# One decoder layer on one core: the output columns of the 64-row tile as two halves side by side, queries and keys in 384-column chunks, gates in three column tiles

## The diff under test

Tile 8 has 64 rows, so its results take only the lower 64 of the 128 PSUM partitions. In five projections (`project_u`, the values, both halves of `project_out`, the shared expert's gate and up, the shared expert's down) its output columns are split: the left half goes to partitions 0 to 63 and the right half to partitions 64 to 127, by `both_halves`, in half as many columns. ScalarE then empties each in two copies; for `project_out` the second half goes through a new buffer `mix_s`, and ScalarE empties both before the squares of L2014. Queries and keys run in chunks of 384, 384 and 320 columns in place of 512, 512 and 64. The forget gates of the three chunks go to three column tiles of one slot (partitions 0, 32 and 64), with VectorE copying them out before it adds the bias.

```diff
--- before.py
+++ after.py
@@ -328,6 +328,7 @@
         sq_o = arena(8704, DA)
+        mix_s = arena(5376, D, parts=NS)
         sq_x1 = arena(4352, D)
@@ -397,7 +398,7 @@
         sq_junk2 = y_buf[:, 0, :]
-        CHUNKS = [(0, 512), (512, 1024), (1024, T)]
+        CHUNKS = [(0, 384), (384, 768), (768, T)]
         ATT = [(i, h) for h in range(H) for i in range(8)]
@@ -589,13 +590,22 @@
+            def both_halves(s_, k, last, lhs, rhs):
+
+                for i in range(2):
+                    ins = pe.matmul(s_[NS * i:NS * (i + 1), 0:rhs[i].shape[-1]], lhs, rhs[i], start=(k == 0), stop=(k == last))
+                return ins
+
             def project_u(t):
...
                 for k in range(KD):
-                    ins = pe.matmul(slot[2 + t % 2][0:rows(t), :], tile_of(hT, t, k), w_u[:, k, :], start=(k == 0), stop=(k == KD - 1))
+                    if t == 8:
+                        ins = both_halves(slot[2], k, KD - 1, tile_of(hT, t, k), [w_u[:, k, 0:256], w_u[:, k, 256:512]])
+                    else:
+                        ins = pe.matmul(slot[2 + t % 2], tile_of(hT, t, k), w_u[:, k, :], start=(k == 0), stop=(k == KD - 1))
                 full(ins, ("U", t))
@@ -713,16 +723,20 @@
                         full(ins, ("QK"[w], n, j))
-            for n, (c0, c1) in enumerate(CHUNKS):
-                fill(pe, ("F", n), 4 + n % 2)
-                for k in range(KD):
-                    ins = pe.matmul(slot[4 + n % 2][0:H, 0:c1 - c0], w_q[:, k, 3 * DA:3 * DA + H], hT[:, k, c0:c1], start=(k == 0), stop=(k == KD - 1))
-                full(ins, ("F", n))
+            fill(pe, "F", 4)
+            for k in range(KD):
+                for n, (c0, c1) in enumerate(CHUNKS):
+                    ins = pe.matmul(slot[4][LANE * n:LANE * n + H, 0:c1 - c0], w_q[:, k, 3 * DA:3 * DA + H], hT[:, k, c0:c1], start=(k == 0), stop=(k == KD - 1))
+            full(ins, "F")
             slots.wait_empty(pe, ("K", 2, 3))
...
                 for k in range(KD):
-                    ins = pe.matmul(slot[2 + t % 2][0:rows(t), :], hT[:, k, t * P:t * P + rows(t)], w_q[:, k, 2 * DA:3 * DA], start=(k == 0), stop=(k == KD - 1))
+                    w_v = w_q[:, k, 2 * DA:3 * DA]
+                    if t == 8:
+                        ins = both_halves(slot[2], k, KD - 1, hT[:, k, SEQ:T], [w_v[:, 0:256], w_v[:, 256:512]])
+                    else:
+                        ins = pe.matmul(slot[2 + t % 2], hT[:, k, t * P:(t + 1) * P], w_v, start=(k == 0), stop=(k == KD - 1))
                 full(ins, ("V", t))
@@ -890,6 +904,13 @@
                 fill(pe, ("W", t, half), half)
+                if t == 8:
+                    for k in range(KA):
+                        lhs = tile_of(oT, t, k) if half else ysT[:, k, SEQ:T]
+                        w_k = w_out[:, half * KA + k, :]
+                        ins = both_halves(slot[half], k, KA - 1, lhs, [w_k[:, 0:512], w_k[:, 512:1024]])
+                    full(ins, ("W", t, half))
+                    return
                 for n in range(2):
@@ -929,7 +950,10 @@
                 for k in range(KD):
-                    ins = pe.matmul(slot[2 + t % 2][0:rows(t), :], h2T[:, k, t * P:t * P + rows(t)], sh_gu[:, k, :], start=(k == 0), stop=(k == KD - 1))
+                    if t == 8:
+                        ins = both_halves(slot[2], k, KD - 1, h2T[:, k, SEQ:T], [sh_gu[:, k, 0:FE], sh_gu[:, k, FE:]])
+                    else:
+                        ins = pe.matmul(slot[2 + t % 2], h2T[:, k, t * P:(t + 1) * P], sh_gu[:, k, :], start=(k == 0), stop=(k == KD - 1))
                 full(ins, ("GS", t))
@@ -955,6 +979,11 @@
                 fill(pe, ("YS2", t), t % 2)
+                if t == 8:
+                    for k in range(2):
+                        ins = both_halves(slot[0], k, 1, hTs[:, k, 0:NS], [sh_d[:, k, 0:512], sh_d[:, k, 512:1024]])
+                    full(ins, ("YS2", t))
+                    return
                 for n in range(2):
@@ -1394,11 +1423,12 @@
             dve.wait_ge(ld["fgate"], 16)
+            full(dve, "F")
             for n, (c0, c1) in enumerate(CHUNKS):
-                full(dve, ("F", n))
-                empty(ts(lf_a[:, c0:c1], slot[4 + n % 2][0:H, 0:c1 - c0], b_fg[0:H, 0:1], None, ALU.add), ("F", n))
-            slots.wait_empty(dve, ("F", 2))
-            slots.wait_empty(dve, ("F", 1))
+                ins = cp(lf_a[:, c0:c1], slot[4][LANE * n:LANE * n + H, 0:c1 - c0])
+            empty(ins, "F")
+            slots.wait_empty(dve, "F")
+            dlink(ts(lf_a, lf_a, b_fg[0:H, 0:1], None, ALU.add))
             dlink(stt(lf, lf_a, -1.0, lf_a, ALU.mult, ALU.max))
@@ -1535,10 +1565,14 @@
                 slots.wait_empty(dve, ("W", t, 0))
-                full(dve, ("W", t, 1))
-                ins = tt(mix, mix, slot[1][0:m, :], ALU.add)
-                empty(ins, ("W", t, 1))
-                slots.wait_empty(dve, ("W", t, 1))
+                if t < 8:
+                    full(dve, ("W", t, 1))
+                    ins = tt(mix, mix, slot[1], ALU.add)
+                    empty(ins, ("W", t, 1))
+                    slots.wait_empty(dve, ("W", t, 1))
+                else:
+                    slots.wait_empty(dve, ("W", t, 1))
+                    dlink(stt(mix, mix, rstd_y[0:m, t:t + 1], mix_s, ALU.mult, ALU.add))
                 dlink(tt(mix, mix, gate_rows[0:m, int(t == 8), :], ALU.mult))
@@ -1839,7 +1873,8 @@
                 else:
-                    empty(f(u_s, src[0:NS, :], ACT.Copy), ("U", t))
+                    f(u_s[:, 0:256], src[0:NS, 0:256], ACT.Copy)
+                    empty(f(u_s[:, 256:512], src[NS:P, 0:256], ACT.Copy), ("U", t))
@@ -1911,7 +1946,11 @@
                 full(act, ("V", t))
-                empty(f(v[0:rows(t), t, :], slot[2 + t % 2][0:rows(t), :], ACT.Copy), ("V", t))
+                if t == 8:
+                    f(v[0:NS, 8, 0:256], slot[2][0:NS, 0:256], ACT.Copy)
+                    empty(f(v[0:NS, 8, 256:512], slot[2][NS:P, 0:256], ACT.Copy), ("V", t))
+                else:
+                    empty(f(v[:, t, :], slot[2 + t % 2], ACT.Copy), ("V", t))
@@ -2005,7 +2044,13 @@
                     act.wait_ge(x1_ready, t - 1)
-                empty(f(h2_tok[0:m, t % 2, :], slot[0][0:m, :], ACT.Copy, scale=rstd_y[0:m, t:t + 1]), ("W", t, 0))
+                if t < 8:
+                    empty(f(h2_tok[:, t % 2, :], slot[0], ACT.Copy, scale=rstd_y[:, t:t + 1]), ("W", t, 0))
+            f(h2_tok[0:NS, 0, 0:512], slot[0][0:NS, 0:512], ACT.Copy)
+            empty(f(h2_tok[0:NS, 0, 512:1024], slot[0][NS:P, 0:512], ACT.Copy), ("W", 8, 0))
+            full(act, ("W", 8, 1))
+            f(mix_s[:, 0:512], slot[1][0:NS, 0:512], ACT.Copy)
+            empty(f(mix_s[:, 512:1024], slot[1][NS:P, 0:512], ACT.Copy), ("W", 8, 1))
             for t in range(NT):
@@ -2045,7 +2090,8 @@
                 alink(f(sh_g[0:m, t % 2, :], slot[2 + t % 2][0:m, 0:FE], ACT.Silu))
-                f(sh_u[t % 2][0:m, :], slot[2 + t % 2][0:m, FE:2 * FE], ACT.Copy).then_inc(sh_gu_out, 1)
+                src = slot[2][NS:P, 0:FE] if t == 8 else slot[2 + t % 2][:, FE:2 * FE]
+                f(sh_u[t % 2][0:m, :], src, ACT.Copy).then_inc(sh_gu_out, 1)
                 act.wait_ge(sh_gu_out, t + 1)
@@ -2055,7 +2101,11 @@
                     act.wait_ge(stored_ys[t % 2], 16 * (t // 2))
-                ins = f(y_buf[0:m, t % 2, :], slot[t % 2][0:m, :], ACT.Copy)
+                if t == 8:
+                    f(y_buf[0:NS, 0, 0:512], slot[0][0:NS, 0:512], ACT.Copy)
+                    ins = f(y_buf[0:NS, 0, 512:1024], slot[0][NS:P, 0:512], ACT.Copy)
+                else:
+                    ins = f(y_buf[:, t % 2, :], slot[t % 2], ACT.Copy)
                 ins.then_inc(ys2_ready, 1)
...
                 act.sem_inc(slots.drained[t % 2], 1)
```

## The program it belongs to

```python
def _hybrid_mixer(h, past, w_in, b_fgate, ...):
    proj = h @ w_in                        # 1024 -> 512 (u) + 512 (q) + 512 (k) + 512 (v) + 8 (gates)
    u = proj[..., :D_SSM]
    q = proj[..., D_SSM:D_SSM + D_ATTN]
    k = proj[..., D_SSM + D_ATTN:D_SSM + 2 * D_ATTN]
    v = proj[..., D_SSM + 2 * D_ATTN:D_SSM + 3 * D_ATTN]
    logf = jax.nn.log_sigmoid(proj[..., D_SSM + 3 * D_ATTN:] + b_fgate)
    y_ssm = ...                            # S5 scan of u, gelu, gated by y_ssm @ w_glu
    o = ...                                # forgetting attention of q, k, v, logf
    merged = jnp.concatenate([_rmsnorm(y_ssm, g_ssm_out), _rmsnorm(o, g_attn_out)], axis=-1)
    return merged @ w_out, ...

def _block(x, c, past, ...):
    x = x + gt1 * mix
    h = _norm_modulate(x, g_norm2, sh2, sc2)
    shared = (silu(h @ w_sg) * (h @ w_su)) @ w_sd        # 1024 -> 256 -> 1024
    routed = ...                           # 6 of 64 experts for each token
    return x + gt2 * (routed + shared)
```

## Where the time went without the edit

| | before |
|---|---|
| median of 3 runs | 1995.32 us (1990.93 to 1997.58) |
| span of the profiled execution | 1993.4 us |
| TensorE matmul (PE) busy | 1785.3 us, 90% |
| TensorE weight load (PEld) busy | 928.9 us, 47% |
| VectorE (DVE) busy | 851.3 us, 43% |
| ScalarE (ACT) busy | 453.2 us, 23% |
| queries and keys, L714, 296 to 427 us | PE 129.36 of 131.00 us, granted clock 0.97 |
| output projection, L896, 811 to 950 us | PE 131.32 of 139.00 us, granted clock 0.97 |
| second norm, 950 to 1032 us | PE 60.17 of 82.00 us, granted clock 0.76 |
| shared expert and routing, 1032 to 1145 us | PE 94.65 of 113.00 us, granted clock 0.89 |
| rounds over the experts, 1145 to 1918 us | PE 771.64 of 773.00 us, DMA share 0.98 |

### Profiler output for the unedited kernel

The page is one execution under the profiler, slowest core; times in us unless marked ns, Lnnn a source line. Parts: engine busy times, 40 slices in busy tenths (PEclk is TensorE's granted clock), DMA queues, the critical chain, the costliest instruction groups (busy, mean ns, idle before and its releaser), DMA issues.

```text
span 1993.4 us, 25248 instructions
## 1 busy us (share of the span) xinstructions
PE 1785.3 (90%) x8920; PEld 928.9 (47%) x8920; DVE 851.3 (43%) x2392; ACT 453.2 (23%) x860; POOL 218.2 (11%) x183
## 2 busy tenths in 40 slices
PE   3898689999888877799778899999999999999985
PEld 1466554544455554455563344444444444444442
DVE  4885710013465563122353343344444344443338
ACT  1223131100354442301441111111111111111122
POOL 0000010000100003100000112222222222222210
PEclk8899689999898898799878899999999999999988
DMA  7861230001010037400045399999999999999666
GB/s 271 355 217 24 76 148 0 1 0 74 19 44 1 1 101 281 161 0 0 33 163 137 141 396 363 379 373 375 379 376 379 377 375 337 369 380 380 172 181 245
DMA packets 108584, 402.95 MB, mean 202 GB/s; under 512 B 27567, under 2 KB 38483, under 8 KB 78748
## 3 DMA queue, kind: packets, MB, share of 16 engines
q1 hardware_dynamic: 89452, 332.13, 43.4%
q0 software_dynamic: 19008, 69.21, 13.1%
HBM read 336.11 MB, written 63.75 MB: 201 GB/s over the span
## 4 chain that ended last, share of the span: by engine, by line
PE 49%; issue 6%; DVE 2%; DMA 1%; ACT 1%; SPq 0%; POOL 0%; POOLq 0%; DVEq 0%; ACTq 0%
PE psum L1044 23%; PE psum L1055 11%; PE psum L896 6%; PE psum L1023 3%; PE psum L1062 1%; PE psum L926 1%; PE psum L932 1%; PE psum L922 1%; PE psum L974 1%; PE psum L939 1%; DVE arena L1797 1%; DMA arena<-h_rows,arena 1%; DVE arena L1783 0%; DVE arena L1785 0%; DMA arena<-moe_rows 0%
## 5 line engine op out<-in xcount | busy, mean ns | idle before, releaser
L1044 PE MATMUL psum<-arena 128*32 128x512 f32 (+2 forms) x2016 | 464.0, 596 | 1.1 <-ACT arena L2071 1.1
L1044 PEld LDWEIGHTS psum<-arena 128*32 128x32 f32 (+2 forms) x2016 | 169.0, 139 | 242.0 <-issue 240.1
L1055 PE MATMUL psum<-arena,tail 128*32 128x512 f32 (+2 forms) x1000 | 231.6, 595 | 0.0
L1729 DVE TENSOR_TENSOR arena<-arena,psum 128x256 f32<-128x256 f32 x65 | 39.6, 609 | 339.3 <-ACT arena L2076 336.3
L2214 POOL DMA_INDIRECT moe_rows<-arena x64 | 101.6, 1588 | 575.8 <-DVE arena L1757 473.8
L1055 PEld LDWEIGHTS psum<-arena,tail 128*32 128x32 f32 (+2 forms) x1000 | 79.9, 138 | 105.3 <-issue 105.3
L714 PE MATMUL psum<-arena 128*128 128x512 f32 (+1 forms) x384 | 127.0, 494 | 0.0
L2076 ACT ACTIVATE arena<-psum 128x256 f32<-128x256 f32 x65 | 25.0, 385 | 444.6 <-PE psum L1044 444.6
L896 PE MATMUL psum<-arena 128*128 128x512 f32 (+1 forms) x288 | 124.3, 593 | 0.6 <-ACT arena L2002 0.6
L755 PE MATMUL psum<-arena 128*128 128x512 f32 (+2 forms) x192 | 87.6, 572 | 13.6 <-ACT arena L1920 13.6
L896 PEld LDWEIGHTS psum<-arena 128*128 128x128 f32 (+1 forms) x288 | 68.5, 239 | 54.9 <-issue 39.5
(11 more groups left out here) (493 smaller groups left out, 2207.9 us busy)
## 6 DMA issues: line engine op xcount, KB each, us to landing
arena<-in_w_exp_gate SPq DMA_DIRECT2D x66, 1024.0 KB, 19.3
arena<-in_w_exp_up SPq DMA_DIRECT2D x66, 1024.0 KB, 24.0
arena<-in_w_exp_down SPq DMA_DIRECT2D x66, 1024.0 KB, 20.8
arena<-in_w_ada SPq DMA_DIRECT2D x12, 2048.0 KB, 9.7
arena<-in_w_ada_final SPq DMA_DIRECT2D x4, 2048.0 KB, 8.0
arena<-in_cache_k SPq DMA_DIRECT2D x32, 256.0 KB, 4.0
arena<-in_cache_v SPq DMA_DIRECT2D x32, 256.0 KB, 3.9
arena<-moe_rows SPq DMA_DIRECT2D x16, 512.0 KB, 11.4
```

Of the source, the lines that this page charges most:

```text
L1044: ins = pe.matmul(slot[2 + par][lo:hi, :].rearrange("p (u n) -> p u n", u=2), xTs[:, par, k, lo:hi], gu, start=(k == 0), stop=(k == KD - 1))
L1055: ins = pe.matmul(slot[1][lo:hi, n * 512:(n + 1) * 512], hTs[:, k, lo:hi], down_ring[at][:, k * D + n * 512:k * D + (n + 1) * 512], start= ...
```

## On the chip

The kernel now needs 1.4% less time.

The changed kernel takes 1968.89 us (median of 4 runs, 1963.37 to 1971.52), against 1996.45 us (median of 4, 1990.93 to 2000.69) for the kernel before in the same session. The ratio is 0.9863, with a 95% interval of 0.9838 to 0.9888: faster by 1.4%, some 27 us.

What follows compares the result with a forecast made beforehand. TensorE was taken to set the end nearly everywhere the change acts. Gains 3.5 x 3 + 7.3 + 9.5 - 1.5 = 25.8 us, less 1 us for emptying, gave about 1970.5 us, range 1963 to 1981.

Steps and rivals of the forecast that it cites:

- tiles in different columns of the array run at the same time: 64-row tile and gates: halved tile 8 returns 3.5 us in each of three projections, gates side by side 9.5 us.
- even chunks return 7.3 us in queries and keys: Queries and keys: 64-column chunks cost 14.5 us, twice their share of columns (7.1 us); even chunks return 7.3 us.
- the output projection's 7 us return nothing: Output projection: TensorE saves 7 us, but ScalarE empties both halves first, so squares start at about 943.8 us, as before.
- the shared expert's last down projection returns nothing: Shared expert's last down projection: it runs while the first gather is awaited, so it returns nothing.
- 1.5 us are lost because VectorE starts the gate's arithmetic later: After the gates: VectorE starts about 2 us later, copies of turned keys queue behind it; 1.5 us taken off.
- 1 us is lost in emptying the first projection's 64-row tile in two copies: Tile 8 in `project_u`: 1 us taken off the gain for its longer emptying.
- The feared turn: Second norm: idle 7.35 to 14 us, clock stays 0.5, 60 us of matmuls become 91, about 2001 us; slower: 0.02.

## Afterwards

### Why the prediction was right, and where its terms were off

The prediction was 1970.5 us (1963 to 1981); 1968.89 us was measured. The main cause is that TensorE sets the pace where the change acts, and that the change lets it do the same work in less time there: five changed stretches are 26.1 us shorter between the two traces, and the medians differ by 27 us. Point by point:

- **Forecast: tiles in different columns of the array run at the same time.** Right, and it is the main cause of 19 of the 26 us. With the three gate chunks computed one after the other, in the same sizes, the gates took 14.7 us, side by side 5.3. With the halves of the 64-row tile computed one after the other in the first projection, the values and the shared expert's gate and up, the same 96 instructions were busy 21.4 us, side by side 11.0, and the stretches from these projections to the next step were 3.2, 3.5 and 3.4 us longer.
- **Forecast: even chunks return 7.3 us in queries and keys.** Right in kind and nearly in size. With the chunks of 512, 512 and 64 columns put back alone the stretch took 125.9 us, and 118.8 to 120.1 us in five traces of kernels with even chunks; by the mean of all traces of either kind the chunks give 6.8 us. The 64-column instructions cost 0.113 us each for columns worth half of that: their pace went by the 128 columns of their weights, as instructions with 64 weight columns and as much data started 0.058 us apart in place of 0.111. (The forecast's own figures, 14.5 less 7.1, give 7.4 us and not 7.3.)
- **Forecast: the output projection's 7 us return nothing.** Right. With that tile computed as before, TensorE was busy 7 us longer, its idle time before the second norm fell from 14.3 to 7.3 us, and the second norm began as soon (21.1 us behind the start of the tile, against 21.2). The cause is ScalarE's order: with seven of its nine squares taken ahead of emptying the tile and the eighth between the tile's two halves, the stretch fell from 21.4 to 15.5 us.
- **Forecast: the shared expert's last down projection returns nothing.** It went from 6.25 to 1.94 us of TensorE, part of the first at the lower clock, and TensorE's wait for the first gathered rows grew from 4.3 to 8.1 us. From TensorE's first product for the gather's indices to the first round of the experts it is 13.8 us in place of 14.5; as this was 13.1 to 14.5 us in eight traces, of this kernel, the one before and variants, the 0.7 us can't be told from nothing. It was not tried alone.
- **Forecast: 1.5 us are lost because VectorE starts the gate's arithmetic later.** The mechanism was right, the size was not: TensorE waited 0.32 us at the third group of turned keys, and with the gates put back one after the other, VectorE's part with them, the stretch behind them was 0.5 us shorter. The term was mis-sized by a factor of three: VectorE's first copy of the turned keys starts 2.2 us later behind the gates' end (21.3 us in place of 19.1), and of that 1.9 us were slack, since in the kernel before the slot was free at 462.1 us and TensorE wanted it at 463.97.
- **Forecast: 1 us is lost in emptying the first projection's 64-row tile in two copies.** Mis-sized as well: of the 3.4 us that TensorE saved there (7.08 to 3.67 us) the stretch kept 3.2, so 0.2 us were lost. ScalarE needs 0.79 us from its first copy to its next work (153.55 to 154.34 us) in place of 0.59 us with one copy (158.88 to 159.47 us). With the halves computed one after the other, so that both copies read partitions 0 to 63, two copies took 0.59 us as well; so it was not their number that cost the 0.2 us.
- **The feared turn (the longer idle keeps the clock at its lower level and costs 31 us) did not come.** TensorE's idle did grow from 7.35 to 14.29 us, but the 75 us behind it had a granted clock of 0.75 before and after, and took 74.7 and 75.4 us. Behind the shorter idle the clock was low too: in both kernels it was 0.50 for the first 8 us of the second norm and 1.00 in the next 3 us.

With the two losses at their measured sizes the forecast's sum is 25.8 + 1.5 - 0.5 - 0.2 = 26.6 us, beside 26.1 us in the changed stretches and 27 us in the medians. That the forecast came within 1.6 us of the median is in part luck: the chunks were taken 0.5 us too high and the two losses 1.8 us too high, and executions of the changed kernel differ by 8 us (1963.37 to 1971.52).

### What to carry to other kernels

A row tile that fills half the partitions of PSUM pays for whole columns. Its output columns can be split and put side by side, here in 3.7 us in place of 7.1, and this returns time wherever TensorE is what the next stage waits for. A short last chunk against full-width weights was paced by the weights and not by its columns (0.111 us for 64 columns against 128 weight columns, 0.058 against 64), so even chunks were better than full ones and a rest. Before counting TensorE's saving, look at the engine that empties it: where that engine takes its list in order and has later work of its own, as ScalarE's squares here, the saving turns into idle time, and the cure can be to move instructions that are ready ahead of the one that waits; here it gave 5.9 us.

### What the runs showed of the hardware

- Three column tiles of 8 weight columns, fed with different data, ran 2.8 times as fast as one after the other, close to the ratio of the columns, 2.83. 16 steps of 384 columns would take 16 x 0.334 = 5.3 us at the pace of the queries and keys (85.5 us for 256 instructions), and the three tiles took 5.3 us together.
- The granted clock in a stage with many short idle times of TensorE differs from one execution to the next: attention with unchanged instructions took 297.0 to 305.2 us in eight traces, among them 299.7 and 305.1 us in two of the kernel before, at a mean granted clock of 0.86 and 0.84. A difference of 5 us there, between one trace and another, says nothing of a change.
